# Loading and summing more modulation blocks in the mixing and output projection stages of a two-layer diffusion trunk

## The chip, the cores and the metric

The kernel runs as one program on all eight cores of one Trainium2 chip, without communication between them. The metric is the device time of the slowest core, in microseconds. Each core has a matrix engine (TensorE, PE), a vector engine (VectorE, DVE), a scalar engine (ScalarE, ACT), GpSimd (POOL) and a queue engine (SyncE, SP) that issues nearly all transfers, in the order in which they are written.

## The reference

One inference step of a trunk of two layers, for context tokens (128) and latent tokens (512), all in float32. Each core computes a window of the latent tokens, one core the context.

```
m = silu(c) @ ada_w[i] + ada_b[i]                    # per layer: 1024 -> 6 x 1024
sh1, sc1, g1, sh2, sc2, g2 = split(m, 6)
h = rmsnorm(x, norm_mix_g) * (1 + sc1) + sh1
x = x + g1 * mixer(h)          # layer 0: Mamba-2 scan || gated convolution; layer 1: neighbourhood attention
h = rmsnorm(x, norm_ffn_g) * (1 + sc2) + sh2
x = x + g2 * conv_ffn(h)       # gelu(dwconv(h @ w_gate)) * (h @ w_up) @ w_down, width 2816
y = rmsnorm(x, final_norm_g)   # after both layers
```

The modulation `m` has 12 sections (6 per layer) of 1024 numbers each. It depends on `c` alone, so it can be computed at any time before it is used.

## The kernel before

Features lie on partitions, tokens along the free dimension. All weights come as 224 slots of 128 x 1024 (512 KB each), in the order of their use: 12 slots of x, B and C (slots 0 to 11), 32 of the mixing stage (`SLOT_MIX`, 12 to 43: eight groups j of four tiles), 16 of the output projection (`SLOT_OUT`, 44 to 59), 66 of the first ConvFFN (`SLOT_FFN0`, 60 to 125: 44 of gate and up, 22 of down), 8 each of values, keys and queries (`SLOT_V`, `SLOT_K`, `SLOT_Q`, from 126), 8 of the attention's output (`SLOT_WO`) and 66 of the second ConvFFN. Slots below `SLOT_Q` go through a ring of six buffers `raw`; from there on `w_more` gives a ring of twelve. A slot's load waits on SP until TensorE has used the slot six (twelve) earlier.

In the mixing stage and the output projection a weight is used as it is. In the other stages below `SLOT_Q` ScalarE rounds it to `w_hi` (line 1080), GpSimd computes the rest `w_lo` (line 548), and TensorE makes three products (lines 588 to 590).

The modulation is a matrix times a vector. It is not done on TensorE: its weight comes as 96 blocks of 128 x 1024 (512 KB each), through a ring of three buffers (`ADA_RING`), and VectorE multiplies a block by the broadcast `silu(c)` and sums it along the free dimension into one column of `mod` (line 1418, a step). Section `s` of `mod` is ready after eight steps. Steps 0 to 15 (the first two sections) run ahead of everything. Of the other 80 each is tied to a slot, or to an attention head:

```
if ada_step_after(n - LEAD) is not None:      # SP, behind the load of slot n
    ada_load(ada_step_after(n - LEAD))        # waits until the step three earlier has run
```

So a block's load is issued behind the weight load four slots later, and whatever SP issues after it waits with it. On VectorE the step stands at a fixed place of its instruction stream, behind the work on the tile of that slot (`ada_after`). Before the change these places are 31 slots of the mixing stage, 17 of the first ConvFFN, the 24 slots of values, keys and queries, and heads 8 to 15.

VectorE's order in the mixing stage, per group j: `mixed(j, 0)`, `decayed(j - 1, 1)`, `mixed(j, 1)`, the states, `decayed(j, 0)`, `scanned(j - 1)`, `mixed(j, 2)`, `weighted(j + 1)`, `mixed(j, 3)`; the step stands at the end of each `mixed`. TensorE runs `scan_out(j - 1)` behind tile 1 of group j, and needs `decayed(j - 1, 1)` for it. In the output projection TensorE runs seven half tiles on `yb`, with the last scan in between, then nine on the normalized `ya`; VectorE makes the last scan's product (line 1674), the reciprocal of the root (1435), `ya` (1700), then a residual per tile (1703), whose squares ScalarE makes (`residual_squares`) behind the splits of the first ConvFFN's weights. In the key stage TensorE turns a value tile behind each key tile (line 934) and needs VectorE's copy `vtok` of two tiles before. In the heads, VectorE first takes the scores out of PSUM (`scored`, line 1799), ScalarE makes the exponential, TensorE transposes it (line 981).

## Time and profile before

| | |
|---|---|
| Time, three runs | 893.08 us median (891.77 to 911.03) |
| The profiled execution | 894.13 us; span 892.4 us on the slowest core, 885.5 to 892.4 over the eight |
| Busy, share of the span | TensorE 88%, VectorE 56%, ScalarE 35%, GpSimd 32% |
| Modulation steps | 96, 159.9 us of VectorE |
| Transfers | 182 MB, mean 204 GB/s |

Busy shares are means over stages with different limits, so the page is read stage by stage. Mixing runs from 143 to 314 us, the output projection to 379, the first ConvFFN from 389 to 603, values, keys and queries from 611 to 692, the heads to 744, the attention's output to 763, the second ConvFFN to the end.

### The profile page before, as it was taken

The page shows a single profiled execution, that of the slowest core. Times are in us where ns is not written, and L with a number is a line of the kernel's source. Part 1 is how long each engine was busy: PE and PEld are TensorE (multiplying, and loading weights), DVE is VectorE, ACT ScalarE, POOL GpSimd, SP SyncE. Part 2 cuts the span into 40 slices and gives each one's busy share as a digit, 9 for nine tenths or more (in the row PEclk, how much of TensorE's full clock was granted, in tenths as well). Part 3 has the DMA queues.
Part 4 walks back from the last instruction along what each step waited for, and adds up shares of the span by engine and source line. Part 5 has one row for each costly group of instructions (what it writes and reads, how often), then busy time and mean ns, then how long its engine had stood idle before and what let it go on. Part 6 is the DMA issues. An engine that isn't in the chain of part 4 may idle for free.

```text
span 892.4 us, 11675 instructions; the slowest of 8 cores (885.5 to 892.4 us)
## 1 busy us (share of the span) xinstructions
PE 780.9 (88%) x4564; PEld 625.2 (70%) x4564; DVE 497.9 (56%) x841; ACT 308.8 (35%) x635; POOL 283.9 (32%) x141
## 2 busy tenths in 40 slices
PE   0369998999999999958999999997978389899996
PEld 0246887788888877748999999996977285344442
DVE  4996873777777723164878874315875353222221
ACT  4115643333333310233445554344332153122220
POOL 1873420000000000444878888896650000000000
PEclk9989999999999999979999999997999699999999
DMA  8686224777676644428676767563699985678890
GB/s 264 180 225 207 72 74 145 208 214 218 210 201 201 187 132 124 148 61 281 211 237 213 238 217 224 177 200 108 218 320 320 320 249 180 211 268 286 286 300 31
DMA packets 57430, 182.16 MB, mean 204 GB/s; under 512 B 6688, under 2 KB 15008, under 8 KB 56864
## 3 DMA queue, kind: packets, MB, share of 16 engines
q1 hardware_dynamic: 52992, 179.33, 64.1%
q10 hardware_dynamic: 4384, 2.10, 0.8%
q8 instruction: 36, 0.59, 0.3%
q14 instruction: 18, 0.15, 0.1%
HBM read 178.78 MB, written 2.62 MB: 203 GB/s over the span
## 4 chain that ended last, share of the span: by engine, by line
PE 58%; DVE 20%; DMA 9%; ACT 5%; issue 3%; POOL 2%; SPq 1%; DVEq 0%; ACTq 0%
PE ps L632 20%; DVE ada L1418 9%; PE ps L1050 9%; DMA ada<-in_ada_w 8%; PE ps L588 4%; PE ps L1065 4%; PE ps L589 4%; PE ps L590 4%; ACT w_hi L1080 2%; DVE f_lo L1717 2%; PE ps L1028 2%; PE ps L830 1%; DMA xf<-in_xf 1%; DVE nt L1508 1%; POOL w_lo L548 1%
## 5 line engine op out<-in xcount | busy, mean ns | idle before, releaser
L548 POOL TENSOR_TENSOR w_lo<-raw,w_hi 128x1024 fp32r<-128x1024 f32 x94 | 237.4, 2548 | 339.5 <-ACT w_hi L1080 339.5
L1418 DVE CUSTOM_DVE_ANT_0 ada<-ada,crow 128x1024 f32<-128x1024 f32 x96 | 159.9, 1673 | 36.3 <-DMA ada<-in_ada_w 35.7
L588 PE MATMUL ps<-h_hi,w_hi 128*128 128x256 f32 (+1 forms) x480 | 142.5, 297 | 18.8 <-POOL h_lo L577 11.8
L590 PE MATMUL ps<-h_hi,w_lo 128*128 128x256 f32 (+1 forms) x480 | 140.4, 292 | 0.0
L589 PE MATMUL ps<-h_lo,w_hi 128*128 128x256 f32 (+1 forms) x480 | 139.9, 291 | 0.0
L632 PE MATMUL ps<-hw,raw 128*128 128x288 f32 x512 | 138.9, 410 | 0.0
L1080 ACT ACTIVATE w_hi<-raw 128x1024 fp32r<-128x1024 f32 x94 | 97.2, 1048 | 43.9 <-DMA raw<-in_weights 43.8
L588 PEld LDWEIGHTS ps<-h_hi,w_hi 128*128 128x128 f32 x480 | 93.1, 194 | 22.5 <-issue 19.0
L632 PEld LDWEIGHTS ps<-hw,raw 128*128 128x128 f32 x512 | 93.6, 191 | 20.5
L589 PEld LDWEIGHTS ps<-h_lo,w_hi 128*128 128x128 f32 x480 | 93.5, 195 | 0.2 <-issue 0.2
L590 PEld LDWEIGHTS ps<-h_hi,w_lo 128*128 128x128 f32 x480 | 93.0, 194 | 0.0
L588 PE MATMUL ps<-f_hi,w_hi 128*128 128x256 f32 x176 | 49.6, 282 | 0.9 <-POOL w_lo L548 0.9
L589 PE MATMUL ps<-f_lo,w_hi 128*128 128x256 f32 x176 | 49.8, 283 | 0.0
L590 PE MATMUL ps<-f_hi,w_lo 128*128 128x256 f32 x176 | 49.7, 282 | 0.0
L1050 PE MATMUL ps<-raw,hq 128*128 128x512 f32 x88 | 43.1, 614 | 0.2 <-DVE hq L1773 0.2
L588 PE MATMUL ps<-hf_hi,w_hi 128*128 128x512 f32 x96 | 41.2, 430 | 2.0 <-DVE cg L1555 2.0
L1845 DVE SCALAR_TENSOR_TENSOR ft<-ps,par,ft 128x127 f32<-128x127 f32 x22 | 6.7, 346 | 64.2 <-ACT ft L1381 64.2
L1050 PE MATMUL ps<-w_more,hq 128*128 128x512 f32 x88 | 41.4, 592 | 0.0
L589 PE MATMUL ps<-hf_lo,w_hi 128*128 128x512 f32 x96 | 40.5, 422 | 0.0
L590 PE MATMUL ps<-hf_hi,w_lo 128*128 128x512 f32 x96 | 40.1, 417 | 0.0
L588 PEld LDWEIGHTS ps<-f_hi,w_hi 128*128 128x128 f32 x176 | 33.4, 190 | 1.3 <-POOL w_lo L548 1.3
L1717 DVE TENSOR_TENSOR f_lo<-fa,f_hi 128x256 fp32r<-128x256 f32 x22 | 33.2, 1510 | 0.5 <-ACT f_hi L1292 0.5
(265 smaller groups left out, 1301.4 us busy)
## 6 DMA issues: line engine op xcount, KB each, us to landing
raw<-in_weights SPq DMA_DIRECT2D x183, 512.0 KB, 4.7
ada<-in_ada_w SPq DMA_DIRECT2D x96, 512.0 KB, 5.9
w_more<-in_weights SPq DMA_DIRECT2D x41, 512.0 KB, 5.5
xf<-in_xf SPq DMA_DIRECT2D x2, 1024.0 KB, 10.2
bias<-in_bias SPq DMA_DIRECT2D x16, 128.0 KB, 6.3
x<-in_xw SPq DMA_DIRECT2D x1, 1152.0 KB, 10.5
dskip<-in_dskip SPq DMA_DIRECT2D x1, 1024.0 KB, 13.3
h<-in_h SPq DMA_DIRECT2D x8, 128.0 KB, 5.9
```

The costliest lines, as they stand in the source:

```text
L548: g.tensor_tensor(w_lo[:, s_ % RING], raw[:, s_ % RING], w_hi[:, s_ % RING], ALU.subtract).then_inc(Z["w_ready"], 1)
L588: t.matmul(out, wh, hi, start=first, stop=False)
L589: t.matmul(out, wh, lo, start=False, stop=False)
L590: return t.matmul(out, wl, hi, start=False, stop=last)
L632: mm = t.matmul(ps[:, bank_of(tile), 0:W], raw[:, slot % RING, seg_of(k)], h[:, k], start=(first and k == 0), stop=(last and k == C - 1))
L830: return t.matmul(ps[:, bank, at:at + P], btok[:, 2 * j // C, c, :], xw[:, (c if r == 0 else STEPS + c), :], start=True, stop=True)
L1028: mm = t.matmul(ps[:, 4 + h, :], ao[:, k, :], wide(slot)[:, half_of(q)], start=(k == 0), stop=(k == C - 1))
L1050: mm = t.matmul(ps[:, j % 2, :], hq[:, k, :], wide(slot)[:, half_of(q)], start=(k == 0), stop=(k == C - 1))
L1065: mm = t.matmul(ps[:, 4 + h, :], f1[:, f, :], wide(slot)[:, half_of(q)], start=(f == 0), stop=(f == FC - 1))
L1080: a(w_hi[:, s_ % RING], raw[:, s_ % RING], ACT.Copy).then_inc(Z["w_high"], 1)
L1418: v.tensor_tensor_reduce(buf, buf, crow[:], 0.5, 0.0, ALU.mult, ALU.add, mod[:, sec, k:k + 1]).then_inc(Z["ada_used"], 1)
L1717: tt(f_lo[:, f, :], fa[:, f % 2, :], f_hi[:, f, :], ALU.subtract).then_inc(Z["ffn_ready"], 1)
```

## The change

Blocks are tied to other slots, and more than one step can stand at a slot. In the mixing stage 48 steps (one per slot, a second one at tiles 0 and 2 of each group) instead of 31; in the output projection 24, two at each of its first twelve slots, instead of none; values keep their eight. The first ConvFFN, keys, queries and heads have none left. On VectorE the output projection's steps stand ahead of the last scan's product (six), ahead of the reciprocal (four), behind `ya` (two) and behind each of the first six residuals (two each). The order of the steps stays, so sections become ready earlier.

```
-ADA_FFN0 = [SLOT_FFN0 + 3 * n for n in range(2 * C + 1)]
-ADA_SLOTS = [*range(SLOT_MIX, SLOT_OUT - 1), *ADA_FFN0, *range(SLOT_V, SLOT_WO)]
-ADA_HEADS = range(C, 2 * C)
+ADA_MIX = sorted([*range(SLOT_MIX, SLOT_OUT), *range(SLOT_MIX, SLOT_OUT, 2)])
+ADA_OUT = [SLOT_OUT + n // 2 for n in range(3 * C)]
+ADA_SLOTS = [*ADA_MIX, *ADA_OUT, *range(SLOT_V, SLOT_K)]
...
+def ada_steps_after(slot):
+    return [ADA_FIRST + n for n, at in enumerate(ADA_SLOTS) if at == slot]
...
-                if ada_step_after(n - LEAD) is not None:
-                    ada_load(ada_step_after(n - LEAD))
+                for step in ada_steps_after(n - LEAD):
+                    ada_load(step)
...
-                if ada_step_at_head(n) is not None:
-                    ada_load(ada_step_at_head(n))
...
             def ada_after(slot):
-                if ada_step_after(slot) is not None:
-                    ada_step(ada_step_after(slot))
+                for step in ada_steps_after(slot):
+                    ada_step(step)
...
             add_square(1, C - 2)
+            for n in range(3):
+                ada_after(SLOT_OUT + n)
             scanned(C - 1)
             add_square(1, C - 1)
+            for n in range(3, 5):
+                ada_after(SLOT_OUT + n)
             inverse(3, W)
             for k in range(C):
                 stt(ya[:, k, :], ...)
+            ada_after(SLOT_OUT + 5)
...
                 if m > 0:
                     add_square(2, m - 1)
+                ada_after(SLOT_OUT + 6 + m)
...
-                ada_after(SLOT_K + m)
             gates_diag(0)
-            for m in range(C):
-                ada_after(SLOT_Q + m)
...
                 scored(n)
-                if ada_step_at_head(n) is not None:
-                    ada_step(ada_step_at_head(n))
```

## Rows read from the trace of the kernel before

**Rows 1.** Busy us by stage: PE, PEld, DVE, ACT, POOL; PEclk, DMA share, GB/s

```profile
143.00:314.00 171.00, 170.14 (x1116) 139.75 (x1115) 122.97 (x249) 61.75 (x197) 0.00 (x0) 0.99 0.67 198
314.00:381.00 67.00, 64.94 (x312) 50.63 (x310) 16.36 (x34) 11.46 (x20) 9.40 (x4) 1.00 0.45 137
...
692.00:708.50 16.50, 1.49 (x10) 1.19 (x8) 7.55 (x16) 2.53 (x6) 0.00 (x0) 0.71 0.98 315
```

**Rows 2.** Chain that ended last, share of the span by engine and line

```profile
PE ps L632 20%; DVE ada L1418 9%; PE ps L1050 9%; DMA ada<-in_ada_w 8%; PE ps L588 4%; PE ps L1065 4%; PE ps L589 4%; PE ps L590 4%; ACT w_hi L1080 2%; DVE f_lo L1717 2%; PE ps L1028 2%; PE ps L830 1%; DMA xf<-in_xf 1%; DVE nt L1508 1%; POOL w_lo L548 1%
```

**Rows 3.** Groups of PE, 640 to 745 us: busy, mean ns, idle before <-releasers

```profile
L981 PE MATMUL ps<-ident,sp 128*128 128x128 f32 x48 | 8.5, 289 | 18.1 <-ACT sp L1333 18.1
L662 PE MATMUL ps<-hq,raw 128*128 128x128 f32 x64 | 7.9, 277 | 2.5 <-DMA raw<-in_weights 1.8 <-ACT hq L1115 0.7
L662 PE MATMUL ps<-hq,w_more 128*128 128x128 f32 x64 | 7.9, 277 | 1.3 <-DMA w_more<-in_weights 1.3
...
L934 PE MATMUL ps<-ident,vf 128*128 128x128 f32 x16 | 3.2, 281 | 5.9 <-DVE vtok L1786 5.9
...
L1000 PE MATMUL ps<-ident,tok 128*128 128x128 f32 x4 | 0.7, 286 | 0.9 <-DVE tok L1806 0.9
```

**Rows 4.** Waits, 640 to 715 us: us in total, times, longest

```profile
DVE ada L1418 <- DMA ada<-in_ada_w: 24.3, 17, 2.7
```

**Rows 5.** Timeline of PE, 648 to 714 us: start, us, what [idle before]

```profile
652.52 0.41 PE L934 MATMUL ps<-ident,vf 128*128 128x128 f32 x2 [1.87 <-DVE vtok L1786]
...
690.16 2.02 PE L662 MATMUL ps<-hq,w_more 128*128 128x128 f32 x16 [1.04 <-DMA w_more<-in_weights]
...
708.55 0.90 PE L981 MATMUL ps<-ident,sp 128*128 128x128 f32 x3 [15.07 <-ACT sp L1333]
...
712.60 0.59 PE L968 MATMUL ps<-kt,qz 128*128 128x256 f32 x2
```

**Rows 6.** Timeline of DVE, 705 to 708 us

```profile
705.51 1.23 DVE L1418 CUSTOM_DVE_ANT_0 ada<-ada,crow 128x1024 f32<-128x1024 f32 x1 [2.13 <-DMA ada<-in_ada_w]
...
707.19 0.56 DVE L1799 CUSTOM_DVE_ANT_0 sp<-ps,bias 128x384 f32<-128x384 f32 x1
```

**Rows 7.** Tile `ada`, 640 to 715 us

```profile
DMA to landing us min/median/max: 4.9/8.8/9.9
```

**Rows 8.** Groups of PE, 395 to 604 us

```profile
L588 PE MATMUL ps<-h_hi,w_hi 128*128 128x288 f32 (+1 forms) x344 | 101.0, 294 | 9.3 <-POOL w_lo L548 7.0 <-POOL h_lo L577 2.3
```

**Rows 9.** Timeline of PE, first ConvFFN

```profile
418.40 0.36 PE L588 MATMUL ps<-h_hi,w_hi 128*128 128x256 f32 x1 [3.84 <-POOL w_lo L548]
```

**Rows 10.** Tile `ada`, 395 to 604 us: ns min/median/max, first and last start

```profile
L1418 DVE CUSTOM_DVE_ANT_0 ada<-ada,crow x17: 1212/3083/3415, 400.6 to 571.2; 128x1024 f32<-128x1024 f32 x17
```

**Rows 11.** Tile `ada`, 143 to 314 us

```profile
L1418 DVE CUSTOM_DVE_ANT_0 ada<-ada,crow x31: 1215/1220/1226, 145.8 to 313.1; 128x1024 f32<-128x1024 f32 x31
...
DMA to landing us min/median/max: 4.8/6.1/7.9
```

**Rows 12.** Timeline of DVE, mixing, end of group 1

```profile
185.00 1.22 DVE L1418 CUSTOM_DVE_ANT_0 ada<-ada,crow 128x1024 f32<-128x1024 f32 x1
...
190.47 0.53 DVE L1635 TENSOR_TENSOR m_buf<-m_buf 128x360 f32<-128x360 f32 x1
...
197.05 0.46 DVE L1649 TENSOR_TENSOR work<-ps,work 128x288 f32<-128x288 f32 x1 [4.32 <-PE ps L632]
```

**Rows 13.** Timeline of DVE, output projection

```profile
327.87 0.46 DVE L1674 SCALAR_TENSOR_TENSOR xs<-ps,work 128x288 f32<-128x288 f32 x1 [9.69 <-PE ps L825]
...
336.83 1.95 DVE L1435 RECIPROCAL rinv<-root 128x288 f32<-128x288 f32 x1 [7.54 <-ACT root L1091]
...
347.94 0.52 DVE L1703 SCALAR_TENSOR_TENSOR x<-ps,mod,x 128x288 f32<-128x288 f32 x1 [5.60 <-PE ps L632]
```

**Rows 14.** Timeline of ACT, end of the output projection

```profile
363.21 1.06 ACT L1080 ACTIVATE w_hi<-raw 128x1024 fp32r<-128x1024 f32 x1 [2.64 <-DMA raw<-in_weights]
...
379.80 1.06 ACT L1080 ACTIVATE w_hi<-raw 128x1024 fp32r<-128x1024 f32 x1 [3.73 <-DMA raw<-in_weights]
```

More of the change, by code:

```diff
@@ L115, in ada_place @@
     return (step % 2, step // 2) if step < ADA_FIRST else divmod(step, C)
-def ada_step_after(slot):
-    return ADA_FIRST + ADA_SLOTS.index(slot) if slot in ADA_SLOTS else None
-assert ADA_FIRST + len(ADA_SLOTS) + len(ADA_HEADS) == ADA_STEPS
-def ada_step_at_head(head):
-    return ADA_FIRST + len(ADA_SLOTS) + ADA_HEADS.index(head) if head in ADA_HEADS else None
+def ada_steps_after(slot):
+    return [ADA_FIRST + n for n, at in enumerate(ADA_SLOTS) if at == slot]
+assert ADA_FIRST + len(ADA_SLOTS) == ADA_STEPS
 SEG = W // LC
```

## The prediction

> **What bounds the kernel now.** I read four views, in this order. First the busy times by stage [rows 1]: in the mixing stage (143 to 314 us) TensorE is busy 170.1 of 171.0 us while the DMA share is 0.67; in the output projection (314 to 381 us) 64.9 of 67.0 at a DMA share of 0.45; from 692 to 708.5 us it is busy 1.5 of 16.5, with the DMA at 0.98 and 315 GB/s. So the two stages that receive work are TensorE stages with DMA to spare, and the place that it leaves is a DMA stage in which TensorE starves. Then the chain that ended last: beside TensorE's own lines it names two modulation items, `DVE ada L1418` with 9% and `DMA ada<-in_ada_w` with 8% of the span [rows 2]. Then TensorE's idle time from 640 to 745 us, by what ended it [rows 3]: 18.1 us before the transposed probabilities (L981), 5.9 us for `vtok` (L934), 2.5 and 1.3 us before the query tiles (L662) and 0.9 us for `tok` (L1000), 28.7 us in all. Last, what stands behind that: VectorE waited 17 times, 24.3 us, for modulation blocks there [rows 4]. TensorE had the first scores ready and stopped at 708.55 - 15.07 = 693.5 us [rows 5], but VectorE, which must take them first, ran its last query-stage block at 705.51 and only then `scored(0)` at 707.19 [rows 6]. A block took 8.8 us to land there [rows 7] and three buffers are all there are, so that chain, not the weights, paced keys, queries and the first scores.
>
> The price of one 512 KB load in a full queue follows from 315 GB/s: 524,288 bytes / 315 GB/s = 1.66 us.
>
> **What it removes.** 41 steps leave: 17 of the first ConvFFN, 16 of keys and queries, 8 of the heads. The eight of the value stage stay, and so does the first `vtok` wait, 1.87 us at 652.52 [rows 5], which stands behind them.
>
> Keys, queries, heads: of 28.7 us of idleness, 1.9 stays (above); 0.7 of the first query tile's 2.5 is ScalarE's [rows 3] and stays; and of the 15.07 some 1.5 stay, since from the start of `scored(0)` to TensorE's restart it is 1.36 us (707.19 to 708.55) whatever came before. That leaves 24.6 us. The idleness also cost the clock: the stretch 692 to 708.5 us, in which TensorE stood still, has 0.71 of the full clock granted [rows 1], so part of it lies at the lower level (1.2 GHz), and the first instructions after the restart still do, by their durations: from 708.55 to 712.60 [rows 5] they take 4.05 us, which I halve for the higher level: 2.0 us. Sum 26.6 us. What is late next there: the weights of the later key and query tiles. Counted from 640 us, the start of the window of rows 3, at most 16 loads lead to the last query weight (the last value-stage blocks, six key weights, eight query weights): 16 x 1.66 = 27 us and one landing of 5 to 9 us, so 672 to 676 us. The last query tile starts at 690.16 now [rows 5] and, 8 us earlier, would at about 682: they come in time.
>
> First ConvFFN: TensorE waited 7.0 us for split weights (`w_lo`) [rows 8]. 3.84 us of it is one wait at 418.40 [rows 9], behind a weight that queues behind the bias, key and value loads issued just before it; I keep it. The rest, 3.2 us, is VectorE held up by steps that take 3.08 us beside GpSimd's splits [rows 10] against 1.22 us in the mixing stage [rows 11], which hold up ScalarE and so the next split. I take 2.5; the bounds are 0 and 7.0.
>
> **What it adds, mixing stage.** 17 more steps, two per group j (behind the first and the third tile). VectorE: 17 x 1.22 = 20.7 us on top of 123.0 busy of 171.0 [rows 1]; as a sum that fits. The order decides. Today the burst of a group begins at 185.00, `decayed` ends at 197.05 - 4.32 = 192.73, and VectorE then idles 4.32 us until the tile at 197.05 [rows 12], behind which TensorE needs that `decayed` for `scan_out`. After the change five steps, not three, lie in that burst, and with three buffers the fourth block can only be loaded when the first has been used, at 186.2. By this stage's landing times (4.8 / 6.1 / 7.9 us, [rows 11]) it lands at 191.0, 192.3 or 194.1. The fifth is issued 1.2 us later, and both steps are done 2.4 us after the fourth landed; `decayed` then takes 2.3 us (190.47 to 192.73). End: 195.7, 197.0 or 198.8, against 197.05: in time by 1.4 us, just in time, or 1.7 us late in each of seven groups. These loads are issued alone and not behind a weight, as today's are, so I take a landing near the shortest and a cost of 1 us for the stage; bounds 0 and 12. The weight loads queue on SP behind these waits, by about 1 us; they are issued five tiles ahead.
>
> **What it adds, output projection.** 24 steps, where there is one now. Here SP's queue matters: a block's load waits until the step three before it has run, and the weights queue behind it. One turn of the ring is landing + step + issue = 4.8 to 6.1 + 1.2 + 0.4 = 6.4 to 7.7 us for three steps. VectorE's last mixing work ends at 327.87 - 9.69 = 318.2 now [rows 13] and two steps later after the change, so step 1 ends near 322. Six steps fill the 9.69 us in which VectorE now waits for the last scan, four the 7.54 us before the root [rows 13]; that scan's result comes some 3 us later, hidden by the two tiles that TensorE runs first. Step 10 ends at 322 + 3 turns = 341 to 345, when the reciprocal can run (336.83 now); the first normalized channel comes 2.4 us later, 343.5 to 347.5. TensorE is through with its seven first halves at 344 (the eighth tile is out at 347.94 [rows 13], 3.9 us of work): it waits 0 to 3.5 us. Step 21 ends at 322 + 6.7 turns + 3.5 us (reciprocal and normalization between) = 368 to 377. Only then is SP through to the first ConvFFN weight. ScalarE splits that one at 363.21 now, and the square of a residual tile stands behind the split [rows 14]. Five such weights follow at 1.66 us; the fifth lands at 368 + 4.8 + 6.6 = 379.5 to 377 + 6.1 + 6.6 = 390. Now it is split at 379.80, and the last square follows 1.06 us later [rows 14]. So that square, and with it the norm and the first ConvFFN, gets 0 to 10 us later. Both costs overlap. A count of bytes speaks for the upper half: 24 + 16 loads x 1.66 = 66 us in a stage of 64. I take 6 us.
>
> The Trainium skill, "DMA: Bandwidth & Descriptors", section Specifications, gives about 358 GB/s as the HBM limit of one core. By that the 40 loads would need an estimated 59 us and the stage could hide them, a sum that is 6 us lower; the fullest stretch here shows 315 GB/s [rows 1], and I stay with that.
>
> Sum: 26.6 + 2.5 - 1 - 6 = 22.1 us gained. The profiled execution took 894.13 us (span 892.4 and 1.7 around it): 872.0. It lies 1.05 us above the median of 893.08, so **871 us**, -2.5%. A measurement of this kernel can tell about 2%, 18 us, from no change.
>
> **The rivals.**
> 1. The output projection hides its loads (landing 5 us or less): no 6 and no 1 us, and up to 3.84 us more where the ConvFFN's long wait goes too: 860 to 866. For it: landing is shortest where the queue is short. Against it: 40 loads fill the stage at the rate seen.
> 2. The loads land late, but not at the worst of the key stage, at about 7 us: a turn costs 8.6 us, step 21 ends at 383, the fifth weight lands at 396.5 and the norm is 17 us late; mixing loses 0.9 x 7 = 6 us. 894.1 - 29.1 + 23 - 1 = 887. For it: both stages go to a DMA share of 0.8 to 1. Against it: in the key stage SP runs ahead into twelve wide buffers; here at most three blocks and a weight are under way, 4 x 1.66 = 6.6 us.
> 3. Slower: the ring of three becomes the clock of both stages. At 9.9 us, the longest landing of the key stage [rows 7], a turn costs 11.5 us, step 21 ends at 402 and the norm is 39 us late, and mixing loses 3.7 x 7 = 26 us: 894.1 - 29.1 + 65 - 1 = 929. Each further us of landing costs 7.7 + 7 us, so the gain is used up at 7.4 us, and 2% slower is reached at 8.6.
> 4. The gain is smaller than the idleness: weights, not blocks, pace keys and queries anyway. Then only the wait before the scores goes (13.6 + 2.0 us, and 2.5 in the ConvFFN), less the 7 added: 882. For it: with the output projection's weights some 28 loads still lie between 640 us and the heads, 46 us. Against it: the count above, by which the last query weight has 6 us to spare.
>
> **How the numbers follow.** Forecast (866 to 876) 0.58; rival 1 0.17; rival 2 (876 to 910) 0.12; rival 3 0.05; rival 4 (878 to 886) 0.08. The range takes in rival 1, the forecast and most of rival 4: 860 to 884. Faster by over 2% means under 875.2: most of the forecast, and rival 1, 0.73. Slower by over 2% (over 910.9): 0.05. Within 2%: 0.22.
>
> **What would show it.** In the profile after: no wait of VectorE for blocks between 655 us and the end of the heads; L981's idleness under 4 us; some 25 us less between the first value tile and the end of the heads; mixing still 171 us, with the idle time before L1649 down from 4.3 us to about 1; in the output projection a DMA share near 1, VectorE waiting for blocks, and the norm behind it up to 10 us later. I am wrong if blocks land in over 7 us in the two receiving stages, or if TensorE is still idle before L981 though no block is left there.

## The result, and the profile after

The changed kernel takes 884.66 us (median of 4 runs, 880.73 to 886.77), the kernel before 893.90 us (median of 4 runs beside it; the front of this document has the 893.08 of its first three). The ratio is 0.990 with a 95% interval of 0.985 to 0.995: about 9 us faster, 1%, where 22 were forecast, and 0.7 us outside the range of 860 to 884. In most executions of the experiments below, as of the kernel before beside them, some cores ran a ConvFFN at a lower granted clock (about 0.94 instead of 0.97 as a core's mean; the second ConvFFN and the end then take 152 to 155 us instead of 128.5), so the experiments are compared by their stages ahead of the second ConvFFN, and a whole time is given only where no core did so.

The profiled execution took 885.32 us; its slowest core is core 5 with a span of 883.6, the fastest (core 3) needed 872.2. Line numbers of the changed kernel are some 8 lower. For the comparison I cut each core's trace at the first or last TensorE product of a stage and took the median of the eight cores (range in brackets):

| stage, us | before | after | change | predicted |
|---|---|---|---|---|
| mixing | 171.0 (170.7-171.3) | 175.2 (172.3-176.6) | +4.2 | +1 |
| output projection and norm, to the first ConvFFN product | 72.8 (72.5-74.4) | 90.3 (88.1-92.3) | +17.5 | +6 |
| first ConvFFN, to the first value tile | 221.2 (220.2-222.3) | 214.8 (211.1-216.2) | -6.4 | -2.5 |
| values and keys | 62.4 (60.8-64.1) | 61.6 (57.5-64.5) | -0.8 | the three together: -26.6 |
| queries, to the first transposed probabilities | 35.7 (33.1-36.1) | 17.2 (17.2-17.2) | -18.5 | |
| heads | 34.9 (33.7-36.4) | 28.7 (28.7-28.8) | -6.2 | |

The sum of the changes is -10.2 us; the last two stages of the kernel did not move. Values and keys, queries and heads together gained what was forecast (25.5 us against 26.6); the price of the output projection was three times the forecast.

First the busy times by stage of the changed kernel, slowest core, over the windows of [rows 1]:

```profile
143.00:314.00 171.00, 166.99 (x1099) 136.91 (x1100) 138.00 (x276) 60.05 (x193) 0.00 (x0) 0.99 0.81 244
314.00:381.00 67.00, 64.28 (x311) 50.26 (x310) 46.30 (x86) 6.37 (x15) 0.00 (x0) 1.00 0.91 275
692.00:708.50 16.50, 15.14 (x119) 13.84 (x119) 1.22 (x5) 6.90 (x20) 0.00 (x0) 1.00 1.01 333
```

The stretch in which TensorE stood still is full now (15.14 of 16.5 us, clock 1.00 instead of 0.71). The receiving stages have gone from a DMA share of 0.67 and 0.45 to 0.81 and 0.91, and TensorE is busy for less of both windows (166.99 us after 170.14, and 64.28 after 64.94). Next TensorE's idle groups from 640 to 745 us, which answer [rows 3], and VectorE's wait for blocks, which answers [rows 4]:

```profile
L973 PE MATMUL ps<-ident,sp 128*128 128x128 f32 x48 | 8.0, 276 | 1.8 <-ACT sp L1325 1.8
L654 PE MATMUL ps<-hq,raw 128*128 128x128 f32 x64 | 7.9, 276 | 0.7 <-ACT hq L1107 0.7
L654 PE MATMUL ps<-hq,w_more 128*128 128x128 f32 x64 | 7.8, 275 | 0.0
...
L926 PE MATMUL ps<-ident,vf 128*128 128x128 f32 x16 | 3.3, 292 | 6.1 <-DVE vtok L1785 6.1
```

```profile
DVE ada L1410 <- DMA ada<-in_ada_w: 4.6, 3, 2.5
```

The 18.1 us ahead of the transposed probabilities are 1.8, no query tile waits for a weight, and VectorE waits three times instead of 17. Only the 5.9 us for `vtok` are still there on this core (6.1).

Now the output projection. A timeline of VectorE (start, us, what, idle before), which answers [rows 13]:

```profile
336.67 0.45 DVE L1666 SCALAR_TENSOR_TENSOR xs<-ps,work 128x288 f32<-128x288 f32 x1
...
347.91 1.95 DVE L1427 RECIPROCAL rinv<-root 128x288 f32<-128x288 f32 x1
...
355.62 0.51 DVE L1701 SCALAR_TENSOR_TENSOR x<-ps,mod,x 128x288 f32<-128x288 f32 x1
```

The last scan's product comes 9 us later than before (327.87), the reciprocal 11 us later (336.83), the first residual 8 us later (347.94). Then the end of the stage, all engines (SPq is SyncE's queue), which answers [rows 14]:

```profile
378.12 1.23 DVE L1410 CUSTOM_DVE_ANT_0 ada<-ada,crow 128x1024 f32<-128x1024 f32 x1 [0.89 <-DMA ada<-in_ada_w]
...
379.76 6.94 SPq L445 DMA_DIRECT2D raw<-in_weights  x6
...
386.41 1.06 ACT L1072 ACTIVATE w_hi<-raw 128x1024 fp32r<-128x1024 f32 x1 [14.30 <-DMA raw<-in_weights]
387.38 0.43 ACT L1095 ACTIVATE sq<-x 128x288 f32<-128x288 f32 x1
387.62 8.14 POOL L540 TENSOR_TENSOR w_lo<-raw,w_hi 128x1024 fp32r<-128x1024 f32 x3 [247.59 <-ACT w_hi L1072]
387.83 2.44 DVE L1661 TENSOR_TENSOR acc<-acc,sq 128x288 f32<-128x288 f32 x1 [6.45 <-ACT sq L1095]
...
390.20 3.36 DVE L1410 CUSTOM_DVE_ANT_0 ada<-ada,crow 128x1024 f32<-128x1024 f32 x1
...
393.49 3.35 DVE L1410 CUSTOM_DVE_ANT_0 ada<-ada,crow 128x1024 f32<-128x1024 f32 x1
...
397.08 0.52 DVE L1701 SCALAR_TENSOR_TENSOR x<-ps,mod,x 128x288 f32<-128x288 f32 x1
...
397.88 0.51 DVE L1701 SCALAR_TENSOR_TENSOR x<-ps,mod,x 128x288 f32<-128x288 f32 x1
...
399.88 0.43 ACT L1095 ACTIVATE sq<-x 128x288 f32<-128x288 f32 x1
...
401.82 1.33 PE L670 MATMUL ps<-acc,ones 128*128 128x288 f32 x2 [15.48 <-DVE acc L1661]
```

Read it from the top. Step 21 ends at 379.3, and only then is SyncE through to the first ConvFFN weight (379.76; six weights in a row). ScalarE has waited 14.30 us for it, splits it at 386.41, and only behind that split squares the fifth residual tile. VectorE waits 6.45 us for that square. Behind the addition of that square stand the last two steps, ahead of the last two residuals, although those tiles have been done since 386 at the latest. GpSimd's splits run at the same time, and the steps take 3.36 and 3.35 us instead of 1.23. The last square comes at 399.88 (before: behind the split at 379.80, so at about 379.80 + 1.06 = 380.86), 19 us late, and TensorE stands still for 15.48 us.

Last the mixing stage, the tile `ada` from 143 to 318 us, which answers [rows 11] (ns and us, min/median/max):

```profile
L1410 DVE CUSTOM_DVE_ANT_0 ada<-ada,crow x47: 1214/1223/1227, 146.1 to 317.7; 128x1024 f32<-128x1024 f32 x47
...
  DMA ada<-in_ada_w: 14.4, 11
...
DMA to landing us min/median/max: 3.6/7.0/9.9
```

The steps cost what they did; a block takes 7.0 us to land instead of 6.1 at the median, and VectorE waits for blocks 11 times, 14.4 us.

### The profile page after: what moved, and what is told of

It reads as the page before. It is cut to its first block, busy times and chain, and to the rows that moved or that the text cites. A ratio compares the mean times of both kernels' runs of the same rounds, so it can differ in the third digit from the quotient of the medians.

```text
span 883.6 us, 11671 instructions; the slowest of 8 cores (872.2 to 883.6 us)
## 1 busy us (share of the span) xinstructions
PE 778.3 (88%) x4564; PEld 625.9 (71%) x4564; DVE 451.2 (51%) x841; ACT 310.8 (35%) x635; POOL 277.4 (31%) x141
## 4 chain that ended last, share of the span: by engine, by line
PE 63%; DVE 17%; DMA 11%; ACT 3%; issue 3%; POOL 2%; SPq 0%; DVEq 0%; ACTq 0%
PE ps L580 10%; PE ps L582 10%; PE ps L581 10%; PE ps L1042 9%; DMA ada<-in_ada_w 8%; PE ps L624 8%; DVE ada L1410 5%; PE ps L1057 4%; DMA raw<-in_weights 2%; PE ps L654 2%; PE ps L1020 2%; PE ps L984 1%; DMA xf<-in_xf 1%; DVE nt L1500 1%; PE ps L822 1%
## 5 line engine op out<-in xcount | busy, mean ns | idle before, releaser
L540 POOL TENSOR_TENSOR w_lo<-raw,w_hi 128x1024 fp32r<-128x1024 f32 x94 | 231.9, 2480 | 359.0 <-ACT w_hi L1072 359.0
L1410 DVE CUSTOM_DVE_ANT_0 ada<-ada,crow 128x1024 f32<-128x1024 f32 x96 | 128.5, 1350 | 40.1 <-DMA ada<-in_ada_w 39.4
L1722 DVE SCALAR_TENSOR_TENSOR ft<-ps,par,ft 128x287 f32<-128x287 f32 x22 | 11.4, 517 | 74.9 <-ACT ft L1277 74.9
L1839 DVE SCALAR_TENSOR_TENSOR ft<-ps,par,ft 128x127 f32<-128x127 f32 x22 | 6.7, 345 | 64.5 <-ACT ft L1373 64.5
L624 PE MATMUL ps<-xs,raw 128*128 128x288 f32 x128 | 31.5, 407 | 3.1 <-DVE xs L1696 2.7
```

Source lines behind the costliest of these rows:

```text
L540: g.tensor_tensor(w_lo[:, s_ % RING], raw[:, s_ % RING], w_hi[:, s_ % RING], ALU.subtract).then_inc(Z["w_ready"], 1)
L624: mm = t.matmul(ps[:, bank_of(tile), 0:W], raw[:, slot % RING, seg_of(k)], h[:, k], start=(first and k == 0), stop=(last and k == C - 1))
L1410: v.tensor_tensor_reduce(buf, buf, crow[:], 0.5, 0.0, ALU.mult, ALU.add, mod[:, sec, k:k + 1]).then_inc(Z["ada_used"], 1)
L1722: st.then_wait(stt(buf[:, 1:W], bank[:, 0:W - 1], par[:, w0:w0 + 1], buf[:, 1:W], ALU.mult, ALU.add))
```

## The experiments

Two things had to be told apart: why the output projection lost 17.5 us, and why the mixing stage lost 4.2. Theory A was: the stage has room for some of the loads, and the rest push the first ConvFFN weight back in SyncE's queue, from which the circle of split, square and step above follows. Theory B: every block costs its share. Later C (the rate of the loads) and D (rate, then VectorE's order) were added. The times are medians of eight cores, cut as above; the last column runs to the first product of the second ConvFFN.

| us | mixing | output projection and norm | first ConvFFN | values and keys | mixing to second ConvFFN |
|---|---|---|---|---|---|
| before | 171.0 | 72.8 | 221.2 | 62.4 | 617.9 |
| after | 175.2 | 90.3 | 214.8 | 61.6 | 607.5 |
| out_tail | 174.3 | 88.2 | 216.0 | 62.8 | 606.8 |
| out16 | 173.7 | 75.9 | 214.3 | 62.8 | 592.4 |
| out8 | 173.8 | 72.8 | 218.1 | 60.9 | 591.3 |
| out0 | 172.9 | 73.1 | 232.7 | 60.4 | 605.2 |
| out_pool | 173.3 | 89.7 | 215.2 | 61.6 | 608.3 |
| out_noload | 175.0 | 73.3 | 214.7 | 62.8 | 590.7 |
| out_half | 174.0 | 80.7 | 214.1 | 62.2 | 596.2 |
| out_ring6 | 172.8 | 84.2 | 214.7 | 61.5 | 599.2 |
| ring6_tail | 173.7 | 81.4 | 215.9 | 60.1 | 597.9 |
| mix1 | 184.7 | 74.1 | 218.9 | 60.3 | 603.5 |
| down16 | 174.6 | 72.7 | 224.4 | 55.9 | 595.2 |
| best_v0 | 170.7 | 77.0 | 217.9 | 55.9 | 588.1 |
| best_v8 | 171.3 | 78.5 | 214.8 | 60.9 | 591.1 |
| fixed24 | 171.2 | 81.9 | 214.9 | 59.3 | 594.0 |
| best2 | 170.8 | 72.8 | 217.6 | 55.9 | 582.9 |

The medians of out_tail and out16 hold two cores whose first ConvFFN took 222 to 224 us; without these no stage in their rows changes by more than 0.7 us.

**out_tail: the last two steps behind the norm.** Against the changed kernel:

```diff
-                ada_after(SLOT_OUT + 6 + m)
+                if m != 5:
+                    ada_after(SLOT_OUT + 6 + m)
...
             normed_window(N_FFN0, 3, maskw[:])
+            ada_after(SLOT_OUT + 11)
```

> VectorE's order alone: the last two output projection steps run behind the norm instead of ahead of the last residuals. Theory A (the stage's loss is its tail: VectorE's last steps and ScalarE's squares stand in a circle behind late weights): the two steps of 3.36 us leave the way; the last split weight landed at 393.33 us in the changed kernel, so the last square moves from 399.9 to about 394.5 and the time falls by some 5 us, to about 879. Theory B (the bytes of the stage are too many, whatever the order): no change, 884 to 885.

Measured: 88.2 us for the stage, 2.1 less. The order on VectorE costs something, but less than A said; by itself it is not the cause. The trace shows why it gives back so little. On core 5 the last square starts at 395.67, 4.2 us earlier than in the changed kernel, but now VectorE's additions run beside GpSimd's splits, which the late weights have put one behind the other (VectorE, core 5; the last line is two additions):

```profile
389.70 2.45 DVE L1661 TENSOR_TENSOR acc<-acc,sq 128x288 f32<-128x288 f32 x1 [7.79 <-ACT sq L1095]
...
395.03 4.68 DVE L1661 TENSOR_TENSOR acc<-acc,sq 128x288 f32<-128x288 f32 x2
```

An addition alone takes 0.45 us. TensorE starts the norm at 399.77, 2.05 us earlier than at 401.82 (the stage begins 0.5 us earlier here).

**out16, out8, out0: fewer steps in the output projection, the rest in the first ConvFFN.**

```diff
-ADA_OUT = [SLOT_OUT + n // 2 for n in range(3 * C)]
-ADA_SLOTS = [*ADA_MIX, *ADA_OUT, *range(SLOT_V, SLOT_K)]
+ADA_OUT = [SLOT_OUT + n // 2 for n in range(16)]         # 8; 0
+ADA_FFN0 = [SLOT_FFN0 + 52 * n // 8 for n in range(8)]   # 16; 24
+ADA_SLOTS = [*ADA_MIX, *ADA_OUT, *ADA_FFN0, *range(SLOT_V, SLOT_K)]
```

> Sixteen steps in the output projection, eight in the first ConvFFN (each priced there at 0.4 us, from the 6 to 7 us that 17 of them cost before). Theory A (threshold: what counts is when the SyncE queue gets to the first ConvFFN weight): step 16 ended at 366 us in the changed kernel, so that weight is issued some 13 us earlier, the norm comes 12 us earlier, and 3 us go to the ConvFFN: about 876. Theory B (every block costs its share of the 16 us lost between mixing and the ConvFFN, 0.67 us): 5 less and 3 more, about 883.

> Eight steps in the output projection, sixteen in the first ConvFFN. Theory A: all of the stage's 16 us come back, 6.6 us go to the ConvFFN: about 875, the same as with sixteen. Theory B: 10.7 us come back and 6.6 go: about 881.

> No step in the output projection, 24 in the first ConvFFN, the mixing stage's 48 as in the change. Both theories: 16 us come back and 9.8 go: about 878. What tells them apart is the way there: under A it is slower than the kernel with eight, under B faster. It also prices the mixing stage's 17 added steps alone, about 4 us.

Measured for the stage: 75.9, 72.8 and 73.1 us. Of the 24 blocks the last 8 cost 14.4 of the 17.5 us, the 8 before them 3.1, the first 8 nothing: a threshold, as A said, and not B's even share. The other side came out differently from both. The ConvFFN takes 8 steps for nothing (214.3), 16 for 3 us (218.1), and 24 cost 18 us (232.7), so out0 lost what it had won. In out0 TensorE's groups from 390 to 604 us (busy, mean ns, idle before) show what was late, and the tile `ada` shows the steps:

```profile
L581 PE MATMUL ps<-h_hi,w_hi 128*128 128x288 f32 (+1 forms) x352 | 105.9, 301 | 21.9 <-POOL w_lo L541 14.5 <-POOL h_lo L570 7.3
```

```profile
L1411 DVE CUSTOM_DVE_ANT_0 ada<-ada,crow x24: 1207/3089/3415, 402.1 to 590.6; 128x1024 f32<-128x1024 f32 x24
```

TensorE waits 14.5 us for split weights, where it waited 7.0 in [rows 8].

**out_pool: the 24 blocks issued from GpSimd's queue.**

```diff
+                    if not SLOT_OUT <= n - LEAD < SLOT_FFN0:
-                    ada_load(step)
+                        ada_load(step)
...
+            for slot in range(SLOT_OUT, SLOT_FFN0):               # GpSimd
+                for n in ada_steps_after(slot):
+                    pool.wait_ge(Z["ada_used"], n - ADA_RING + 1)
+                    g.dma_start(ada[:, n % ADA_RING], i["ada_w"][n]).then_inc(L[f"pool{n % ADA_RING}"], 16)
...
```

> The changed kernel with the 24 output projection blocks issued from GpSimd's queue instead of SyncE's; same bytes, same ring of three, same order on VectorE. Theory A (the weights of the first ConvFFN wait in SyncE's queue behind the ring): SyncE issues the first of them near 360 us as before the change, not near 380, the split weights are there in time, and from the end of the mixing stage to the first ConvFFN product it takes 80 to 84 us instead of 90 (74 before the change); what is left is VectorE's own order. Theory B (bytes): the weights only trade places with blocks, and it stays at 88 to 92 us.

Measured: 89.7 us. SyncE no longer waited for the ring, and next to nothing was gained. Weights and blocks traded places. On core 2 (the slowest) the first ConvFFN weight is split at 379.24, with no wait for it, where core 5 of the changed kernel splits it at 386.41; but the blocks come later, and the step before the sixth residual ends at 390.7, not at 380.9. So SyncE's queue alone is not the cause, and that half of A has fallen. GpSimd's splits stand behind the issue of the last block here and start at 387.33 (387.62 in the changed kernel), so the run doesn't show what earlier splits would have given.

**out_noload: VectorE's 24 steps without their loads.** The blocks of the stage aren't loaded and the steps don't wait for a load; three of the modulation's sections are wrong for it.

```diff
+                    if not SLOT_OUT <= n - LEAD < SLOT_FFN0:
-                    ada_load(step)
+                        ada_load(step)
...
-                dve.wait_ge(L[f"ada{n % ADA_RING}"], 16 * (n // ADA_RING + 1))
+                first = ADA_FIRST + len(ADA_MIX)
+                if not first <= n < first + len(ADA_OUT):
+                    left_out = len(ADA_OUT) // ADA_RING if n >= first else 0
+                    dve.wait_ge(L[f"ada{n % ADA_RING}"], 16 * (n // ADA_RING + 1 - left_out))
+                else:
+                    dve.wait_ge(Z["ada_used"], n - ADA_RING + 1)
```

> The changed kernel without the loads of the 24 output projection blocks: the steps run on what is left in the buffers, so the three modulation sections that they make are not those of the reference. This prices VectorE's 24 steps alone. Theory A (loads, ring and queue make the loss, not VectorE's work): 74 to 77 us from the mixing stage to the ConvFFN, and the whole some 14 us faster than the changed kernel. Rival (24 steps on VectorE are themselves too many there, 30 us and more in 64, ahead of the reciprocal and the residuals): 80 us and more.

Measured: 73.3 us. The same 24 steps at the same places, the two slow ones among them, cost 0.5 us when they don't wait for blocks. So nearly all of the loss hangs on the loads. The timeline of VectorE shows why the order does no harm here:

```profile
375.87 3.36 DVE L1416 CUSTOM_DVE_ANT_0 ada<-ada,crow 128x1024 f32<-128x1024 f32 x1
...
382.48 0.52 DVE L1707 SCALAR_TENSOR_TENSOR x<-ps,mod,x 128x288 f32<-128x288 f32 x1 [2.12 <-PE ps L625]
```

The last step is as slow (3.36 us), but it ends before TensorE has finished the last tile, for which VectorE waits 2.12 us.

**out_half: half the bytes of each block.** The second half of a buffer is what was left in it; the same three sections are wrong.

```diff
-                load(None, ada[:, n % ADA_RING], i["ada_w"][n], f"ada{n % ADA_RING}")
+                cols = slice(0, HALF if ADA_SLOTS[n - ADA_FIRST] in ADA_OUT and n >= ADA_FIRST else D)
+                load(None, ada[:, n % ADA_RING, cols], i["ada_w"][n][:, cols], f"ada{n % ADA_RING}")
```

> The changed kernel with only the first half of each of the 24 output projection blocks loaded (the other half of a buffer is what was left in it, so three modulation sections are not those of the reference): as many loads, waits and steps, half the bytes of the blocks. From the end of the mixing stage to the first ConvFFN product, 74 us before the change and 90 after it. Theory C (bytes at the rate that the eight cores together get here: 24 blocks, 16 weights and 5 ConvFFN weights, 45 loads at about 2.0 us): 33 loads' worth, 66 us, hidden: 74 to 77 us. Rival (a fixed latency per turn of the ring of three): landings shorten by little, 83 to 90 us.

Measured: 80.7 us (78.0 to 85.3 by core), between the two. Half the bytes give back 9.6 of the 17 us that leaving out all of them gives back. Neither theory holds as it was put: the bytes count, but half of them isn't hidden.

**out_ring6: six buffers from the tenth step on.** Three more modulation buffers (`deep`) over `cs` and `xw`, which are dead behind the last scan; the blocks alternate between the two threes.

```diff
+        deep = Arena(at_cs).take("deep", [P, ADA_RING, D])
...
-                if n >= ADA_RING:
-                    sp.wait_ge(Z["ada_used"], n - ADA_RING + 1)
-                load(None, ada[:, n % ADA_RING], i["ada_w"][n], f"ada{n % ADA_RING}")
+                name, at = ada_place_of(n)           # deep or ada
+                if len(ada_loads(n)) > 1:
+                    sp.wait_ge(Z["ada_used"], ada_loads(n)[-2] + 1)
+                elif name == "deep":
+                    sp.wait_ge(Z["ya_ready"], C)
+                load(None, (ada if name == "ada" else deep)[:, at], i["ada_w"][n], f"{name}{at}")
...
```

> The changed kernel with three more modulation buffers from the tenth output projection step on, over the mixing stage's decay and weighted-input buffers, which are dead by then; same bytes, same order on VectorE. Theory C (rate): the blocks only queue longer; they land later after their issue and the same 88 to 91 us pass from the mixing stage to the ConvFFN. Rival (latency of the ring of three): with six under way the blocks come at 1.66 us each as in the key stage, and it takes 82 us or less.

Measured: 84.2 us, 6.1 less: again between. The busy times from 340 to 365 us (last two columns: DMA share, GB/s), and the landing of blocks in the buffers `ada` (from 318 to 400 us, in out_ring6 from 336), in the changed kernel first:

```profile
340.00:365.00 25.00, 22.28 (x93) 17.18 (x92) 16.59 (x31) 1.39 (x3) 0.00 (x0) 1.00 0.88 265
```

```profile
DMA to landing us min/median/max: 3.9/6.4/8.5
```

And in out_ring6:

```profile
340.00:365.00 25.00, 22.34 (x92) 17.20 (x92) 20.83 (x38) 1.33 (x3) 0.00 (x0) 1.00 1.00 335
```

```profile
DMA to landing us min/median/max: 7.4/12.3/13.6
```

With three buffers the DMA engines were not always busy: 265 GB/s at a share of 0.88, 1.98 us per 512 KB. With six they were: 335 GB/s at 1.00, 1.57 us each, though a load took twice as long from issue to landing. All cores show it (251 to 293 GB/s against 331 to 340). So a ring of three costs rate here; that more than six buffers would give no more follows from the share of 1.00 and was not tested.

**ring6_tail: six buffers, and the last two steps behind the norm.** The edits of out_ring6 and out_tail together, and on SyncE, as keys and values go where `deep` lies:

```diff
                     sp.wait_ge(Z["slot_used"], SLOT_FFN0)
+                    sp.wait_ge(Z["ada_used"], ADA_FIRST + len(ADA_MIX) + len(ADA_OUT))
```

> Out_ring6 with, beside the three more buffers, the last two output projection steps behind the norm on VectorE (and SyncE's loads of keys and values into those buffers' place held until these steps have run). Theory D (two causes one behind the other: the rate of a ring of three, then the circle of late weight, split, square and the two slow steps ahead of the last residuals): out_ring6 took 84.3 us from the mixing stage to the ConvFFN; without the two steps the last square follows the split of the fifth weight at about 386 us instead of 392 to 394, so 78 to 79 us. Rival (the weights alone set the norm): 83 to 85 us.

Measured: 81.4 us (79.9 to 84.3), 875.07 us as a whole. The two causes add up (6.1 and 2.1 alone, 8.9 together), but not to the 12 that D expected. What is left is shown by ScalarE's timeline in it:

```profile
381.31 1.06 ACT L1089 ACTIVATE w_hi<-raw 128x1024 fp32r<-128x1024 f32 x1 [13.94 <-DMA raw<-in_weights]
...
388.19 0.44 ACT L1112 ACTIVATE sq<-x 128x288 f32<-128x288 f32 x1 [0.19 <-DVE x L1719]
```

The first ConvFFN weight still lands only at 381.3: it was issued at 366.4, and eight loads that were issued earlier landed in these 14.9 us. That part is the bytes: from 318 us to the fifth ConvFFN weight 40 loads land on this core, one every 1.70 us. The rest is what followed in out_tail too. With the weights late, GpSimd's first four splits run as one block from 382.51 to 392.43, and VectorE's additions beside them:

```profile
382.73 2.46 DVE L1679 TENSOR_TENSOR acc<-acc,sq 128x288 f32<-128x288 f32 x1 [7.01 <-ACT sq L1112]
...
388.08 4.68 DVE L1679 TENSOR_TENSOR acc<-acc,sq 128x288 f32<-128x288 f32 x2
```

From the start of the last square to the end of the additions it takes 4.5 us here (388.19 to 392.68); before the change, when the splits came one by one, it took 0.9. So on this core an estimated 3.6 us of what is left are these additions; no run took the two apart.

**mix1: the mixing stage's doubled steps behind another tile.** On out8:

```diff
-ADA_MIX = sorted([*range(SLOT_MIX, SLOT_OUT), *range(SLOT_MIX, SLOT_OUT, 2)])
+ADA_MIX = sorted([*range(SLOT_MIX, SLOT_OUT), *2 * [*range(SLOT_MIX + 1, SLOT_OUT, 4)]])
```

> The kernel with eight output projection steps (out8), and of the mixing stage's six steps per group three behind the second tile and one behind each other, so that three and not five steps stand together ahead of the decays at the end of a group. Theory A (the burst of five makes the mixing stage's loss, 171.0 to about 174 us): 171 to 172 us. Rival (17 more blocks slow the weights or VectorE wherever they stand): still 173 to 175 us.

Measured: 184.7 us, 11 more; neither theory had that. TensorE's waits in the stage (us in total, times, longest):

```profile
PE ps L844 <- DVE carried L1603: 11.5, 7, 3.1
```

The waits ahead of the scan product (L811 below) are gone, but three steps behind tile 1 now stand ahead of VectorE's states, for which TensorE waits in seven groups. With the same 48 steps in the stage, VectorE's order within a group decides.

**best_v0 and best_v8: the mixing stage's order, and the steps spread.** The steps of a group's first tile stand behind `decayed` and not ahead of it; 16 steps in the output projection.

```diff
-                ada_after(SLOT_MIX + 4 * j + s_)
+                if s_ > 0:
+                    ada_after(SLOT_MIX + 4 * j + s_)
...
                     decayed(j - 1, 1)
+                ada_after(SLOT_MIX + 4 * j)
                 mixed(j, 1)
...
+ADA_OUT = [SLOT_OUT + m for m in (0, 1, 5, 6, 7, 8, 9, 10) for n in range(2)]
+ADA_FFN0 = [SLOT_FFN0 + 52 * n // 16 for n in range(16)]     # best_v8: 8 here, 8 in the value stage
...
```

> Mixing 48, but the two steps of a group's first tile behind the decays and not ahead of them; output projection 16, four ahead of the last scan's product and twelve behind the normalization; 16 in the first ConvFFN and its down tiles, none in the value stage. Mixing: if its loss is the burst ahead of the decays, 171 to 172 us instead of 174 to 175; rival (the blocks' landing): no change. From the mixing stage to the ConvFFN 73 to 75 us, ConvFFN gate and up 145, value and key stage 56. About 4 us faster than out8, some 3.5% faster than before.

> As best_v0, with 8 in the first ConvFFN and 8 in the value stage: gate and up 141 to 142, value and key stage 57 to 62 by core. Within 2 us of best_v0; slower if the slowest core is set by the value stage's wait.

Measured: mixing 170.7 and 171.3, what it took before the change, with the same 48 blocks. So the mixing stage's 4 us were the burst ahead of the decays. In the changed kernel the burst of the last group looks like this (VectorE and TensorE, then TensorE's waits for the decays from 143 to 330 us):

```profile
303.97 1.23 DVE L1410 CUSTOM_DVE_ANT_0 ada<-ada,crow 128x1024 f32<-128x1024 f32 x1 [2.36 <-DMA ada<-in_ada_w]
...
306.80 0.59 DVE L1633 SCALAR_TENSOR_TENSOR m_buf<-sel,dskip,m_buf 128x360 f32<-128x360 f32 x1
...
307.50 0.35 PE L811 MATMUL ps<-m_buf,xtok 128*64 128x72 f32 x4 [0.58 <-issue]
```

```profile
PE ps L811 <- DVE m_buf L1633: 2.0, 2, 1.3
PE ps L811 <- issue: 1.1, 2, 0.6
```

The output projection took 77.0 and 78.5, where 73 to 75 were expected: steps behind the late residuals push the norm back (best2 below moves them). Without blocks in the value stage the value and key stage takes 55.9 us on every core, with eight 57.6 to 63.2. The whole of best_v0 is 863.49 us.

**down16: steps two by two in the down stage, none in the value stage.** On out8, with two steps ahead of each of the eight down tiles and eight in gate and up:

```diff
+ADA_DOWN = [SLOT_FFN0 + 2 * FC + FC * m // C for m in range(C)]
+ADA_FFN0 = [*[SLOT_FFN0 + 5 * n for n in range(C)], *sorted(2 * ADA_DOWN)]
...
-                ada_after(SLOT_FFN0 + 2 * FC + m)
+                ada_after(ADA_DOWN[m])
```

> Mixing 48 and output projection 8 as in out8; the other 16 steps of the ConvFFN become eight behind its gate and up tiles and sixteen behind its eight down tiles, two each, and none is left in the value stage. Theory A (on several cores the value stage's blocks hold the value and key weights back in SyncE's queue): from the first value tile to the first query tile 57 us on every core instead of 57 to 62, the ConvFFN and down stage as in out16 (some 214 us to the first value tile, against 218 in out8): about 6 us faster than out8. Rival (the value stage waits for something else, and the down stage has no room): no change there, and the down tiles get longer by up to 2 x 1.2 us each.

Measured: values and keys 55.9 on every core, as expected, but the ConvFFN with its down tiles 224.4 and not 214: slower than out8 up to the second ConvFFN (595.2 against 591.3); 871 us as a whole. What the ConvFFN lost to the steps of the down stage was not followed up.

**fixed24: the change's own assignment, mended.** ring6_tail with the mixing order of best_v0.

```diff
  (the edits of ring6_tail, and of best_v0 those on mixed and decayed)
```

> The change's own assignment (48, 24, none in the ConvFFN, 8 in the value stage) with three faults mended: six buffers in the output projection, its last two steps behind the norm, and in the mixing stage the first tile's steps behind the decays. If these are the causes of what the prediction missed, the mixing stage takes 171 us, the output projection and norm 78 to 80, and the first TensorE product of the second ConvFFN comes some 16 us earlier than in the changed kernel: about 868 us undisturbed, near the 871 that was predicted. Rival (something else keeps the loss): 880 and more.

Measured: mixing 171.2, output projection and norm 81.9 (expected 78 to 80), 594.0 us to the second ConvFFN, 13.5 less than the changed kernel (expected 16). A whole time to compare was not measured; with what the changed kernel's slowest core needs outside of this stretch (885.3 - 611.5 = 273.8) the slowest core here (596.6) would give an estimate of 870 us. TensorE's waits in the mixing stage of it:

```profile
PE ps L860 <- DVE xs L1558: 2.7, 1, 2.7
PE ps L860 <- DVE carried L1620: 0.9, 1, 0.9
```

No wait for decays is left (the first of these stands at the start of the stage, and the kernel before has both).

**best2: the output projection's 16 steps early.** best_v0 with

```diff
+ADA_OUT = [SLOT_OUT + m for m in (0, 1, 2, 3, 5, 6, 7, 8) for n in range(2)]
```

> As best_v0, with the 16 output projection steps earlier: eight up to the root, eight behind the normalization up to the third residual, none behind a later one. The first ConvFFN weight is then issued before 362 us, and the norm, 12.5 us after the last output tile in best_v0, comes after 8.5 to 10: 2 to 4 us faster than best_v0's 863.5, if the eight early steps don't hold up the reciprocal (as ten did on some cores in out16, by 3 us).

Measured: 72.8 us for the stage, nothing lost with 16 blocks in it, and 858.51, 860.05 and 860.32 us as a whole. Against the 893.08 us of the kernel before that is 3.7% less (860.05 / 893.08 = 0.963). Eight steps ahead of the reciprocal didn't hold it up. The norm in it, to be read against 401.82 and 15.48 above:

```profile
382.34 0.75 PE L671 MATMUL ps<-acc,ones 128*128 128x288 f32 x2 [2.54 <-DVE acc L1663]
```

## Why the prediction was wrong

**The step that failed is the term of the output projection:** 6 us, with 0 to 10 for the norm; it was 17.5. Followed on core 5 by the prediction's own marks (steps are counted from the first of the output projection): step 1 ended at 324.8 (322 forecast; the mixing stage was late). From there a turn of the ring took (379.3 - 324.8 - 5.4) / 6.67 = 7.4 us, where 5.4 is the reciprocal and the normalization (347.91 to 353.34; 3.5 forecast); that is within its 6.4 to 7.7, so step 21 ended at 379.3, just past the upper end of 377. The five weights landed at 393.3, past the upper end of 390. And then the link was missing. The prediction let the last square follow the fifth weight's split by 1.06 us, as before the change. It came at 399.88, 6.5 us after the landing, because the last two steps stood ahead of the last residuals, behind an addition that waited for a square, which in turn waited for the first late split; and there a step takes 3.36 us. The upper end of 10 us was thus short by 3.3 for the landing and 5.5 for the order, which makes the 19 us of core 5; and the prediction took 6, not the upper end, though it wrote down that the bytes spoke for it. Its sign of being wrong, landings over 7 us in the two stages, would not have warned clearly: the medians are 7.0 and 6.4.

What these 17.5 us are made of, by the experiments: VectorE's order 2 and the ring of three 6, together 9 (out_tail, out_ring6, ring6_tail); the other 8 to 9 stay with both mended and go only when loads go or come earlier (out16, out_noload, best2). The path on core 5 puts 5.5 us on the order and the experiment 2, because without the two steps the additions run beside the splits instead. Of the 8 to 9, an estimated 3.6 are such additions (ring6_tail); that the others are the bytes of the queue is argued from the landings and has no run of its own. The price per load was too low: 1.66 us, from the 315 GB/s of a stage that has the ring of twelve. A ring of three fills it less, 1.98 us at 265 GB/s. In the changed kernel 41 loads landed from 318.3 to 393.3 us, one every 1.88 us.

The Trainium skill, "DMA: Bandwidth & Descriptors", section Specifications, gives about 358 GB/s as the HBM limit of a core, an estimate of 60 us for 41 loads. The fullest stretch shown here has 335 GB/s, and with three buffers it is 265; the trace decides, and it decides against that sum, as the 41 loads took 75 us.

**Mixing: mechanism right, size off.** The prediction had the burst of five ahead of `decayed`, and gave 0, just in time, or 1.7 us late per group by landing times of 4.8, 6.1 and 7.9. It took the shortest because these loads don't stand behind a weight. They landed in 7.0 us at the median, and it cost 4.2 us (1 forecast, bounds 0 and 12). Moving two steps behind `decayed` gave all of it back.

**First ConvFFN:** 6.4 us gained, 2.5 forecast, within the bounds of 7. TensorE's waits for split weights in the stage fell from 6.9 to 8.4 us by core to 0.5 to 3.6, some 4.5 us. What is left on core 5 is the one wait that the prediction kept, 3.15 us now (437.78) after 3.84; so its mechanism holds, and the other waits were worth more than its 3.2. Where the other 2 us come from is not shown. A few steps are free there and many are not (0, 3 and 18 us for 8, 16 and 24).

**Queries, the first scores, heads:** the mechanism as forecast, the size 2 us more (24.7 us gained, where its terms for these two stages add up to 22.6). The wait ahead of the transposed probabilities fell from 18.1 to 1.8 us, the query weights came in time, and rival 4 (weights pace these stages) didn't come true. **Values and keys** kept their wait: 0.8 us gained, where 4 were counted. That the sum of the three stages came out (25.5 against 26.6) is thus in part luck. The `vtok` wait went down on core 0 (57.5 us for the stage), but not on core 5 (64.5):

```profile
663.91 3.31 DVE L1410 CUSTOM_DVE_ANT_0 ada<-ada,crow 128x1024 f32<-128x1024 f32 x1 [1.79 <-DMA ada<-in_ada_w]
```

```profile
670.37 0.66 PE L926 MATMUL ps<-ident,vf 128*128 128x128 f32 x2 [6.12 <-DVE vtok L1785]
```

The eighth block of the value stage comes late, its step takes 3.31 us, and the copies of `vtok` stand behind it. Core 5 is the slowest core, but the wait alone doesn't make it so: core 3, with 64.1 us for the stage, is the fastest. Kernels without these blocks take 55.9 us on every core.

Rival 2 came nearest: a turn of 8.6 us, norm 17 us late, 887 us. Its time was right to within 3 us. That is in part luck: its ring was too slow (8.6 us a turn against 7.4), and the norm came as late by an order that it didn't have.

With the ring, the order of the last steps and the order in the mixing stage mended (fixed24), the change's own assignment comes to an estimated 870 us, near the 871 of the forecast, by errors that cancel: 9 us for the output projection where 6 were forecast, no mixing loss where 1 was, and 6.3 us gained in the first ConvFFN where 2.5 were.

## What to carry to other kernels

Price a load by the rate of a stage with as many buffers under way, not by that of the fullest stage, and count the loads of the stage that follows too: here 16 blocks cost nothing when placed early (best2), and the 8 beyond them 17.5 us, some 2 us each, about the 1.88 us between two landings. For work put in order on one engine ask what its last items stand ahead of when they come late: all 24 steps cost 0.5 us when nothing was late, and the last two alone 2 us when it was. Where moved work is put between two waits of a group can decide more than how much it is: the same 48 steps gave 171, 175 and 185 us in the mixing stage.

## What the runs showed of the hardware

A VectorE step takes 1.22 us alone and up to 3.4 us beside GpSimd's splits (in the output projection 3.36, in the ConvFFN 3.09 at the median), and an addition of two 128x288 tiles 2.2 to 2.5 us instead of 0.45. The Trainium skill, "SBUF — State Buffer", section "Who interferes with whom", says that a VectorE instruction with two inputs in SBUF contends with a GpSimd instruction that reads SBUF, and calls the port pair that they share an exclusive lock. The trace agrees that they hold each other up: a step is 3.36 - 1.23 = 2.1 us longer, less than one split (2.34 us at the shortest), and of the four splits at the end of the changed kernel's output projection the longest takes 3.32 us.

From issue to landing a 512 KB load took 3.3 to 4.4 us where weights come nearly one at a time (the first ConvFFN's down tiles, changed kernel, core 5), 6.4 at the median with three buffers for blocks beside the weights, and 12.3 with six; from three to six the rate rose by only a quarter, from 265 to 335 GB/s.
